# Two expert weight blocks asked for at another point of the load queue

### What does this kernel compute?

```python
def hier_moe(h, wg, we, w_gate, w_up, w_down):
    ...
    top_p, top_i = lax.top_k(pf, TOP_K_EXPERTS)
    ...
    gate = jnp.einsum('bld,edf->blef', h, w_gate)
    up = jnp.einsum('bld,edf->blef', h, w_up)
    act = jax.nn.silu(gate) * up * combine[..., None]
    return jnp.einsum('blef,efd->bld', act, w_down)
```

### What does the change do?

The request for the seventh block (second half of the third pair's gate and up weights) waits until all five groups of rows are turned, and the request for the eighth (the second pair's down weights) until the five row writes have landed. Before, both waited for the first gather. The load of the number of rounds, which came before them in the queue, now comes behind them.

```diff
                     sp.wait_ge(w_used, T_END)
                     down_in(r, 0)
                     gate_up_in(r, 2, 0)
+                    sp.wait_ge(s_row_ps, NR)
+                    gate_up_in(r, 2, 1)
+                    for k, n in enumerate((2, 1, 1, 1)):
+                        sp.wait_ge(s_h2w[k], 16 * n)
+                    down_in(r, 1)
                     sp.wait_ge(s_slot, 1)
                     sp.reg_load(trips, rounds_i[0:1, 0:1])
-                    sp.wait_ge(gath[0], r * (16 * NP // XG) + 16)
-                    gate_up_in(r, 2, 1)
-                    down_in(r, 1)
                     for p in range(3, NP):
                         for half in range(2):
                             gate_up_in(r, p, half)
```

### What did one profiled run look like?

The page is one execution under the profiler, slowest core; times in us unless marked ns, Lnnn a source line. Parts: engine busy times, 40 slices in busy tenths (PEclk is TensorE's granted clock), DMA queues, the critical chain, the costliest instruction groups (busy, mean ns, idle before and its releaser), DMA issues. The chain is left out here.

```text
span 1462.9 us, 19398 instructions
## 1 busy us (share of the span) xinstructions
PE 1338.8 (92%) x7097; PEld 964.3 (66%) x7097; DVE 694.5 (47%) x1415; ACT 257.5 (18%) x554; POOL 146.9 (10%) x279
## 2 busy tenths in 40 slices
PE   5999999999999999999989998999999899877864
PEld 2787677788787787776767776788878633222223
DVE  1535677555667675210105556775567612111125
ACT  2201111122222521110112121410001300000001
POOL 0223100000000000222210002000001211111001
PEclk9899999999999999999999998899999889999985
DMA  9463213323313323555552110512236499999935
GB/s 366 152 137 105 99 59 129 116 58 116 115 58 121 103 63 123 186 165 190 187 210 75 33 30 30 219 58 72 86 104 275 180 394 419 419 420 419 420 163 183
DMA packets 65280, 250.87 MB, mean 171 GB/s; under 512 B 9802, under 2 KB 19434, under 8 KB 51978
## 3 DMA queue, kind: packets, MB, share of 16 engines
q1 hardware_dynamic: 48850, 213.63, 39.3%
q0 software_dynamic: 10112, 20.47, 4.2%
q10 hardware_dynamic: 6232, 15.61, 3.7%
HBM read 234.47 MB, written 22.91 MB: 176 GB/s over the span
## 5 line engine op out<-in xcount | busy, mean ns | idle before, releaser
L350 PE MATMUL psum<-arena 128*128 128x272 f32 x1792 | 423.6, 394 | 1.6 <-DVE arena L1903 1.6
L350 PEld LDWEIGHTS psum<-arena 128*128 128x128 f32 x1792 | 339.2, 190 | 81.7 <-issue 6.7
L362 PE MATMUL psum<-arena 128*128 128x272 f32 x1064 | 249.3, 393 | 2.6 <-DVE arena L2078 2.3
L362 PEld LDWEIGHTS psum<-arena 128*128 128x128 f32 x1064 | 199.8, 189 | 52.2 <-issue 10.2
L2587 PE MATMUL psum<-arena 128*64 128x512 f32 x512 | 119.4, 612 | 23.2 <-DMA arena<-in_w_gu 20.8
L1255 PE MATMUL psum<-arena 128*128 128x272 f32 x512 | 123.3, 398 | 0.0
L1255 PEld LDWEIGHTS psum<-arena 128*128 128x128 f32 x512 | 96.4, 191 | 25.7 <-DVE arena L1380 3.6
L2587 PEld LDWEIGHTS psum<-arena 128*64 128x64 f32 x512 | 36.2, 138 | 95.7 <-issue 72.2
L2609 PE MATMUL psum<-arena 128*64 128x512 f32 x256 | 63.4, 639 | 18.8 <-issue 16.1
L1380 DVE TENSOR_TENSOR arena<-arena,psum 128x272 f32<-128x272 f32 x16 | 7.0, 439 | 132.8 <-ACT arena L1332 126.5
L2661 DVE TENSOR_TENSOR arena<-arena,psum 128x256 f32<-128x256 f32 x16 | 6.8, 422 | 133.4 <-ACT arena L2652 133.4
(11 more groups left out here) (375 smaller groups left out, 1393.2 us busy)
## 6 DMA issues: line engine op xcount, KB each, us to landing
arena<-in_weights SPq DMA_DIRECT2D x153, 512.0 KB, 4.3
arena<-in_w_gu SPq DMA_DIRECT2D x32, 2048.0 KB, 34.9
arena<-in_w_down SPq DMA_DIRECT2D x16, 2048.0 KB, 35.5
arena<-in_weights ACTq DMA_DIRECT2D x16, 512.0 KB, 4.4
arena<-in_pages_k POOLq DMA_DIRECT2D x40, 128.0 KB, 3.4
arena<-in_x SPq DMA_DIRECT2D x2, 2176.0 KB, 13.6
arena<-in_pages_v SPq DMA_DIRECT2D x32, 128.0 KB, 3.0
arena<-in_pages_v POOLq DMA_DIRECT2D x32, 128.0 KB, 3.5
```

The costliest lines, as they stand in the source:

```text
L350: mm = pe.matmul(out[:, h, :], lhsT=w_of(n, c), rhs=act[:, c, h * HALF:(h + 1) * HALF], start=(c == 0), stop=(c == DC - 1))
L362: mm = pe.matmul(out, lhsT=w[:, c * P:c * P + P], rhs=x[:, c, :], start=(c == 0), stop=(c == 3))
```

### What were the times without the change?

| | |
|---|---|
| median of 3 runs | 1464.3 us (1462.03 to 1466.68) |
| the profiled execution | 1464.54 us, span 1462.9 us |
| busy, share of the span | TensorE 92%, VectorE 47%, ScalarE 18%, GpSimd 10% |
| last turn of rows (L2365) | 1158.45 us, 1.05 us long |
| last of five row writes asked for (L2304) | 1162.97 us, lands 2.9 us later |
| first turn of gathered rows (L2567) | 1171.92 us |
| last product of the expert part (L2609) begins | 1415.34 us |

### Did it help?

The edit hardly moved the run time (+0.39%).

The changed kernel takes 1470.4 us (median of 8 runs, 1464.9 to 1474.7) against 1463.6 us of the kernel before in the same sessions (8 runs, 1459.3 to 1468.0): a ratio of 1.0039, 95% interval 1.0021 to 1.0057, so about 5.7 us slower.

The account below looks back on a forecast made before the run. Transfer engines were taken to bound the kernel where the change acts; 5 to 7.5 us of queue gone, less 2.5 us of delay and 1 us for an empty queue, gave 1461.5 us, within 1457 and 1466.5.

Parts of the forecast that it names:

- what bounds this part: Expert part, 1200 to 1300 us: transfer engines bound it, share 1.02; the end moves with the ninth block's start.
- The queue ahead of the ninth block: At the ninth block's request: it stands behind the eighth by 5 to 7.5 us, a wait gone after the change.
- the price of an empty one: At the ninth block's request: starting an empty queue was put at 1 us of loss.
- the delay of the first turn: Seventh block beside the last row writes, eighth beside the first gather: 2.5 us of delay estimated.
- The sum: Over the whole change: 5 to 7.5 us less 3.5, so 1.5 to 4 us gained, 2.8 in the middle.
- The worst case that was written down: Row writes held up 5 us by a whole block, a slow gather another 5, against 5 gained: 1469 us.
- The 9.2 us that it took for a gather among blocks: First gather: 4.2 us alone, while the five gathers among block transfers have a median of 9.2 us.

Follow-up runs that it names:

- second traces: The changed kernel and the kernel before, each run once more unaltered; ratios to the kernel before 1.0027 (1.0010 to 1.0045) and 1.0019 (1.0001 to 1.0037).

### Why was the prediction wrong?

**The main cause.** The kernel came out 0.39% slower (5.7 us) where a gain of 2.8 us was forecast. The change makes the first gather late, and with it the ninth block, on which the forty last blocks hang. Counted from the request for the fifth block, the ninth was asked for 6.9 us later (42.3 against 35.4) and landed 2.9 us later (50.9 against 48.0); in second traces of both kernels it landed 4.2 us later. Of the first turn's 7.2 us of delay, 4.1 us arose because the gather waits for the row writes, whose last one now stood beside the seventh block (8.4 us to landing in place of 2.9), and 3.1 us because the gather ran beside the eighth (7.3 us in place of 4.2). With the wait for the row writes taken out of the changed kernel (its gathers read rows of an input) the gather was asked for as early as before and the ninth block landed at 43.7, 4.2 us earlier than before: the same two early requests then help. That kernel took 0.9981 (0.9964 to 0.9997) of the time of before.

**Right: what bounds this part.** The prediction said that transfers bound the expert part and that the end moves with the moment at which the ninth block begins to move. From the ninth block's landing to the end of the span it was 267.1 to 269.2 us in all eight traces, altered or not, and the share of the transfer engines from 1200 to 1300 us was 1.02 before and 1.01 after.

**The queue ahead of the ninth block was right, the price of an empty one too small.** The queue was put at 5 to 7.5 us. Before, the eighth block landed 7.6 us after the ninth was asked for, and the ninth 5.0 us after the eighth; with nothing ahead of the ninth, the 7.6 us were gained. Against that stood 1 us for starting an empty queue, for which no row was given. The ninth block now took 8.6 us from request to landing in place of those 5.0, so the price was 3.6 us. The net gain was 4.0 us (12.6 less 8.6) where 4 to 6.5 had been put; in second traces it was 3.3 (12.3 and 9.0).

**Wrong, and decisive: the delay of the first turn.** The sum took 2.5 us for it, one figure for both the seventh block beside the last row writes and the eighth beside the first gather. It was 7.2 us, and 8.0 in the second traces. The gather beside a block used up that figure by itself (3.1 us); for the row writes, which cost 4.1, nothing was left. A price of their own, 5 us, they had only in the worst case, where they belonged in the likeliest: in both traces of the changed kernel and in the run with the seventh block alone the last write took 8.3 to 8.8 us. The signs were in the trace of before: the last write was asked for at 1162.97 us, 3.5 us after the last turn (1158.45 plus 1.05), and the turn is what released the seventh block's request, so a 2 MiB block was bound to be asked for ahead of that write. Put right, the sum is 6.9 us later for the ninth block's request (7.2 for the first turn, less 0.3 because the first half of the first pair took less) and 3.6 for the empty queue, less 7.6 for the queue that is gone: 2.9 us slower.

**The worst case that was written down (1469 us) came close to the 1470.4, in part by luck.** It had the two delays that came, at 5 us each (4.1 and 3.1 measured), and stood for 5 us of loss, where the ninth block's landing accounts for 2.9 and 4.2. The 9.2 us that it took for a gather among blocks was misread, too: it is the median of five gathers, of which the first two landed in 4.0 us with hardly a block beside them and the others in 9.2, 11.9 and 13.8.

**Why either half alone costs nothing.** With only the seventh block early the first turn was 4.6 us late and the kernel measured 1.0003 of before (0.9985 to 1.0021); with only the eighth early, 3.3 us late and 1.0001 (0.9978 to 1.0024). Each alone empties the queue ahead of the ninth block, which is worth 4 us and pays for its own delay; but the queue can be emptied only once. Both together add their delays (7.2) against the same 4 us. With both asked for only when the row writes had landed, the gather ran beside two blocks (9.4 us), the first turn was 5.2 us late, the ninth block landed 1.4 us later, and the kernel measured 1.0011 (0.9992 to 1.0030).

**The clock in this part was not the cause.** TensorE stood idle longer just before the first turn (8.42 us in place of 1.18), and in both kernels the first half of the first pair's products began at a granted clock of 0.50, the lower of its two levels (1.2 and 2.4 GHz; 1175 to 1179 us before, 1188 to 1192 after), and ended at the higher; but they took 8.97 us after and 9.28 before (8.67 and 9.22 in second traces), so nothing was lost there.

**How the block held up the last write.** The DMA view splits the bytes by queue. Kernel after, 1172 to 1173 us: packets, MB, share of the 16 engines; "q1" carries SyncE's blocks, "q10" the row writes (2.23 MB in all, the size of the five writes):

```profile
q1 hardware_dynamic: 34, 0.28, 66.4%
q10 hardware_dynamic: 36, 0.15, 35.7%
```

and the kernel before, 1160 to 1161 us, with no block to move:

```profile
q10 hardware_dynamic: 111, 0.41, 100.2%
```

Beside the block the row writes moved 0.15 MB in a microsecond in place of 0.41: the two queues moved nearly as many packets each, but a packet of the block holds twice the bytes. In the run with the seventh block alone it was 34 and 35 packets in the same microsecond, in the changed kernel's second trace 98 and 95 from 1166 to 1169 us. The last write was not alone, either: a write of 512 KB stood ahead of it in its queue, itself asked for 0.6 us after the block. From 1168 to 1176 us that queue moved 0.70 MB, so the data itself was late and not only the signal of its landing. The Trainium skill, "DMA: Bandwidth & Descriptors", section "Queues, rings and completion order", says that each transfer engine takes turns between the queues it has work for, a packet at a time; the trace agrees, with its 34 and 36 packets.

**What stays open.** By the ninth block's landing the change costs 3.6 us (mean of two traces each). The two batches of runs gave 5.7 and 4.0 us, and a batch of the kernel before against itself gave 2.8 us where nothing differs, so the rest is within what batches scatter. The late start in the changed kernel's first trace (6.0 us) lay for the most part in an earlier stage that took 157.2 us there and 151.1 in the second trace of the same kernel; whether a smaller part of it belongs to the change was not settled.

### What carries over to other kernels?

Before a load is moved into a hole, look for who else is using the hole: here it held a short chain (row writes, then a gather) whose small transfers were quick only while they had the transfer engines for themselves, and each large block put beside one of them made the chain 3 to 5 us longer. The gain was no more than the wait in the queue ahead of the next limiting load (7.6 us here, 4 us after the price of starting an empty queue), although 10 us of transfer were moved ahead. In the list of what a request waits for, find the last one on the chain to the next limit, and let the small transfers of that chain go first.

### What did the runs show of the hardware?

- A load of 2 MiB and row writes of another queue, both under way, moved nearly equal numbers of packets (34 and 36 from 1172 to 1173 us in the changed kernel), at 8 and 4 KB a packet, so the writes had 0.15 MB in that microsecond in place of 0.41 without a load.
- A write of 128 KB that stood behind a write of 512 KB in its queue, both asked for after a block of 2 MiB, took 8.3 to 8.8 us in place of 2.9 and landed within 0.8 us of the block: 1176.05 and 1176.0 us in the run with the seventh block alone, 1173.8 and 1173.6 in the changed kernel's second trace, 1176.6 and 1177.4 in its first.
- The first gather of a pair's rows by GpSimd's indirect DMA takes 3.9 to 4.2 us from its request to the turn that waits for it when the engines are free, 7.3 to 7.4 us beside one block of 2 MiB (5.3 beside the last 2 us of one), and 9.4 us beside two.
- A block of 2 MiB asked for with nothing ahead of it takes 8.0 to 9.0 us to land beside the blocks that follow it, while in the full stream one costs 5 us.
